# Compressed-key scores in one matmul per tile, and the compressed value product issued last

### What is the reference?

```python
def _masked_softmax(s, mask):
    s = jnp.where(mask, s.astype(jnp.float32), -jnp.inf)
    m = jnp.max(s, axis=-1, keepdims=True)
    m = jnp.where(jnp.isfinite(m), m, 0.0)
    e = jnp.exp(s - m)
    l = jnp.maximum(jnp.sum(e, axis=-1, keepdims=True), TINY)
    return e / l, (m + jnp.log(l))[..., 0]
...
    s = jnp.einsum('bqgre,bige->bqgri', qg, kc) * SCALE
    p_cmp, _ = _masked_softmax(s, (cmp_last[None, :] <= t[:, None])[:, None, None, :])
    o_cmp = jnp.einsum('bqgri,bige->bqgre', p_cmp.astype(vc.dtype), vc)
...
    o = g[..., 0:1] * o_cmp + g[..., 1:2] * o_slc + g[..., 2:3] * o_win
```

### Which lines change?

Each of the eight query tiles of a `c` unit used two matmuls of 64 columns that added up in PSUM; now one matmul has both parts of the keys as its 128 moving columns and writes both results side by side. The scores of a `c` unit are so 1,024 columns wide, and `score_banks` is told so. VectorE adds the first part to the mask, and then the second part to that, in two instructions. In `pv` of the window units the product of the compressed probabilities with their values moves from the first place to the last one of its accumulation.

```diff
@@ score_banks, width
-        return {"c": TILES * NS, "sd": SDW, "sc": NCMP, "sl": PAST, "sw": SWW}[kind]
+        return {"c": 2 * TILES * NS, "sd": SDW, "sc": NCMP, "sl": PAST, "sw": SWW}[kind]
@@ qk, kind "c"
                     for k in range(TILES):
-                        lhs, dst = qT[p % 2][:, k * P:(k + 1) * P], out[:, k * NS:(k + 1) * NS]
-                        nc.tensor.matmul(dst, lhs, kc_AB[:, g, 1, :], start=True, stop=False)
-                        last = nc.tensor.matmul(dst, lhs, kc_AB[:, g, 0, :], start=False, stop=True)
+                        last = nc.tensor.matmul(out[:, 2 * k * NS:2 * (k + 1) * NS], qT[p % 2][:, k * P:(k + 1) * P],
+                                                kc_AB[:, g].rearrange("p a n -> p (a n)"), start=True, stop=True)
                     last.then_inc(s_filled, 1)
@@ pv, kinds "d", "l", "w"
-                    else:
-                        c = UNIT["c", p, 0]
-                        emptied(pe, ("tr", c, 0), ("tr", c, 1))
-                        nc.tensor.matmul(o_ps[:, 0:2 * P], vc_split[:, (p - HB) // RA, :], pc[:, j * P:(j + 2) * P], start=False, stop=False)
                     v = v_held[slot_of(m)]
                     for x, blk in enumerate(blocks):
                         half = slice(x % 2 * E, (x % 2 + 1) * E)
                         last = nc.tensor.matmul(o_ps[half, 0:2 * P], v[:, blk, :], pT[:, n % 2, x, :],
-                                                start=(first and x < 2), stop=(kind != "l" and x >= len(blocks) - 2))
+                                                start=(first and x < 2), stop=(kind == "d" and x >= len(blocks) - 2))
+                    if kind == "w":
+                        c = UNIT["c", p, 0]
+                        emptied(pe, ("tr", c, 0), ("tr", c, 1))
+                        last = nc.tensor.matmul(o_ps[:, 0:2 * P], vc_split[:, (p - HB) // RA, :], pc[:, j * P:(j + 2) * P], start=False, stop=True)
                     last.then_inc(pv_done, 1)
@@ low, kind "c"
-                    ch.step(nc.vector.tensor_tensor(e, src[:, 0:w], masks[:, M_CMP - SEQ:M_CMP - SEQ + w], ALU.add))
+                    parts = src[:, 0:2 * w].rearrange("p (a x n) -> p a x n", x=2, n=NS)
+                    ch.step(nc.vector.tensor_tensor(e3, parts[:, :, 0], masks[:, M_CMP - SEQ:M_CMP - SEQ + w].rearrange("p (a n) -> p a n", n=NS), ALU.add))
+                    ch.step(nc.vector.tensor_tensor(e3, parts[:, :, 1], e3, ALU.add))
                     ch.step(nc.vector.tensor_reduce(c_min[:], e3, AX, ALU.min))
```

### What did one profiled run look like?

How to read it: one execution, slowest core, us unless ns; L and a number is a source line. 1 busy time by engine, 2 the same in 40 slices (tenths; PEclk the granted TensorE clock), 3 DMA queues, 4 the chain that set the end, 5 groups by cost and what they waited for, 6 DMA issues and landing times. The chain is left out here.

```text
span 1945.5 us, 31487 instructions
## 1 busy us (share of the span) xinstructions
PE 1826.0 (94%) x12115; PEld 1539.0 (79%) x12115; DVE 1041.1 (54%) x2536; ACT 755.8 (39%) x1583; POOL 264.0 (14%) x344
## 2 busy tenths in 40 slices
PE   5999998988999889999987999999999999999998
PEld 4777787886777666666656889989989989989987
DVE  5978835335666566666654444344444444444444
ACT  4544433205777556655543233222212212213211
POOL 1000000003444344444430000000000000000000
PEclk8999999998999999999998999999999999999999
DMA  5233233515666322232236221212213113112202
GB/s 187 89 111 130 106 118 105 167 25 136 180 172 165 91 92 89 90 116 85 86 92 201 76 79 61 92 65 74 78 66 107 46 66 108 44 65 92 82 22 97
DMA packets 172107, 192.30 MB, mean 99 GB/s; under 512 B 55334, under 2 KB 138534, under 8 KB 169688
## 3 DMA queue, kind: packets, MB, share of 16 engines
q1 hardware_dynamic: 169618, 175.70, 28.9%
q0 software_dynamic: 2352, 14.73, 2.2%
HBM read 168.72 MB, written 59.81 MB: 117 GB/s over the span
## 5 line engine op out<-in xcount | busy, mean ns | idle before, releaser
L2274 PE MATMUL o_py<-f_h_hi,m_gu_hi 128*128 128x384 f32 (+1 forms) x1056 | 196.7, 328 | 0.5 <-DVE m_gu_lo L2458 0.5
L2274 PE MATMUL o_py<-f_h_lo,m_gu_hi 128*128 128x384 f32 (+1 forms) x1056 | 195.3, 327 | 0.0
L2274 PE MATMUL o_py<-f_h_hi,m_gu_lo 128*128 128x384 f32 (+1 forms) x1056 | 195.3, 327 | 0.0
L1847 DVE CUSTOM_DVE_ANT_0 l_e<-l_s,k_masks 128x1024 f32<-128x1024 f32 (+3 forms) x192 | 138.4, 721 | 103.9 <-PE l_s L1492 101.2
L2274 PEld LDWEIGHTS o_py<-f_h_hi,m_gu_hi 128*128 128x128 f32 x1056 | 176.8, 188 | 10.8 <-issue 8.1
L1792 ACT ACTIVATE l_e<-l_e,l_nmin 128x640 f32<-128x640 f32 (+11 forms) x224 | 169.0, 754 | 33.8 <-DVE l_nmin L1847 32.0
L2274 PEld LDWEIGHTS o_py<-f_h_lo,m_gu_hi 128*128 128x128 f32 x1056 | 176.9, 188 | 0.0
L2274 PEld LDWEIGHTS o_py<-f_h_hi,m_gu_lo 128*128 128x128 f32 x1056 | 176.9, 188 | 0.0
L2509 DVE SCALAR_TENSOR_TENSOR a_kv_nat<-m_ext,m_taps,a_kv_nat 128x384 f32<-128x384 f32 (+1 forms) x66 | 37.9, 574 | 170.5 <-ACT m_ext L2397 157.4
L2396 ACT ACTIVATE a_kv_nat<-o_py,m_taps 128x384 f32<-128x384 f32 (+1 forms) x33 | 21.6, 655 | 272.8 <-PE o_py L2274 272.8
L1532 PE MATMUL l_t<-k_ident,l_e 128*128 128x128 f32 x816 | 123.6, 276 | 0.2 <-DVE l_pT L1844 0.2
(11 more groups left out here) (305 smaller groups left out, 3642.5 us busy)
## 6 DMA issues: line engine op xcount, KB each, us to landing
m_raw_gu<-in_w_gate SPq DMA_DIRECT2D x22, 512.0 KB, 4.0
m_raw_gu<-in_w_up SPq DMA_DIRECT2D x22, 512.0 KB, 5.3
m_raw_d<-in_w_down SPq DMA_DIRECT2D x11, 1024.0 KB, 4.8
k_first<-in_w_in SPq DMA_DIRECT2D x5, 2048.0 KB, 8.2
a_kd_k<-in_state_dil SPq DMA_DIRECT2D x8, 1024.0 KB, 8.2
a_kd_v<-in_state_dil SPq DMA_DIRECT2D x8, 1024.0 KB, 7.9
a_kd_k<-in_cache_slc SPq DMA_DIRECT2D x128, 64.0 KB, 1.9
k_w<-in_w POOLq DMA_DIRECT2D x4, 1024.0 KB, 6.4
```

What stands on the lines that cost most here:

```text
L1847: return nc.vector.tensor_tensor_reduce(out=dst, in0=src, in1=m, scale=1.0, scalar=CLAMP, op0=ALU.add, op1=ALU.min, accum_out=low)
L2274: last = nc.tensor.matmul(bank[q % 2][:, 0:w], ws[k][:, m, c, :], hs[:, c, t0:t0 + w], start=(j == 0 and c == 0), stop=(j == 2 and c == KC ...
```

### How fast was the old version?

| what | us |
|---|---|
| median of 3 executions (1945.65 to 1949.38) | 1948.7 |
| the profiled execution's own time | 1947.66 |
| its span in the profile | 1945.5 |
| TensorE matmuls busy | 1826.0 (94%) |
| TensorE weight loads busy | 1539.0 (79%) |
| VectorE busy | 1041.1 (54%) |
| ScalarE busy | 755.8 (39%) |
| GpSimd busy | 264.0 (14%) |

### What was predicted before the run?

The prediction took a path crossing engines around the compressed unit, TensorE through VectorE and GpSimd, as the bound: about 0.2 us later scores plus 0.7 us for the second add, 8 x 0.9 = 7 us longer, 1956 us, range 1950 to 1960.

### What happened to the run time?

| | before | after |
|---|---|---|
| median of 10 executions, us | 1949.04 (1945.65 to 1951.48) | 1956.72 (1953.06 to 1960.09) |
| span of the profiled execution, us | 1945.5 | 1954.9 |
| TensorE matmuls busy, us | 1826.0 | 1823.2 |
| VectorE busy, us | 1041.1 | 1047.1 |

What follows compares the result with a forecast made beforehand.

Steps and rivals of the forecast that it cites:

- What the eight matmuls are worth: Compressed unit's scores on TensorE: taking out eight of sixteen matmuls, 0.11 us apart, saves about 0.9 us per pass, 7 us in all.
- The bank wait: Compressed scores must wait for the preceding unit's mask, ending 1.05 us after their old start; last starts about 0.2 us later.
- No slack takes it up: Way from the compressed unit's minimum through GpSimd and ScalarE back to its turn on TensorE: moves by the same 0.9 us.
- a second path: Window unit `w7`, which started at 701.07 behind the compressed unit's minimum, now has to wait for it by the bank rule.
- A pass was put at 0.9 us more: Compressed unit's minimum ends about 0.9 us later: scores about 0.2 us later, second add and step 0.7 us more.
- the moved product, put at nothing: Compressed value product, moved last in its accumulation: keeps its cost, as it waited for nothing worth saving.
- eight passes had been counted: All eight passes holding a compressed unit pay 0.9 us each: 8 x 0.9 = 7 us longer.
- nothing later would take the loss up: After these passes: no later wait on a DMA is there to absorb the 7 us.
- The other side: Mask wait and second add fall into TensorE's older work, 7 us of matmuls come off: 1942 us; faster by over 0.2%: 0.09.

### Why was the prediction right?

The kernel took 1956.7 us where 1956 had been predicted, and the mechanism was the predicted one. That the two differ by less than 1 us is in part luck: two smaller errors, named below, nearly cancel. A pass is here one of the eight that hold a unit of the compressed branch; what it takes is read from its period in a trace, at a granted TensorE clock of 1.00.

**The main cause.** Giving the compressed unit's scores 1,024 columns makes it take two of the three score banks, so its matmuls must wait until VectorE has masked the unit before it, which they had not needed to do. With this reservation alone, and the sixteen matmuls as they were, a pass took 45.95 us instead of 44.82: 1.13 us more, which is more than the 0.89 us that halving the matmuls brings when it is done alone. The second add, alone, costs another 0.73 us a pass. The moved product, alone, costs 0.08. 1.13 and 0.73, less 0.89, and 0.08 make 1.05; the pass of the whole change was measured 1.07 us longer, and seven such passes are 7.5 of the 7.7 us between the medians. The price of the reservation rests on one pass, as the clock fell in the other six of that run; each of the others stands in at least six passes.

**What the eight matmuls are worth.** About 0.9 us a pass had been read from their spacing of 0.11 us. With half the matmuls left out and one bank kept, a pass was 0.89 us shorter and the kernel 0.44% faster, at 1941.28 us. So the saving is real, and it is spent on the wait: in the change TensorE stands idle for 0.86 us ahead of the compressed scores and then needs half the time. Matmuls with 64 moving columns followed each other at 0.11 us before, and eight with 128 moving columns were loaded in 0.97 us, the last load 0.19 us long, which is 0.11 us from one to the next too. So the spacing here did not depend on the number of moving columns, and half as many matmuls take half the time. The Trainium skill, "TensorE: Matmul & The Clock Gate", section "LDWEIGHTS (loading the stationary operand)", gives the time of a weight load as its number of columns divided by 1.2 GHz, from which an estimate of 107 ns follows for 128 columns. The spacing of 0.11 us agrees with that figure, though the row of a single load reads 0.19 us; that the loads are what sets the spacing was not tested.

**The bank wait.** The prediction had the scores start 1.05 us later against the mask ahead of them, and the last of them 0.2 us later. That held: they started 1.11 us later, the last of the eight (at 0.11 us from one to the next) 0.2 us later, and VectorE's first add 0.27 us later. The gap of 0.86 us ahead of the compressed scores came in seven of the eight passes, 6.0 us in all, and no wait for VectorE stood there before. The Trainium skill, "Perfetto Trace Analysis", section "Optimization Strategy", says that the same gap repeating on the engine that should be saturated can mean too little SBUF or PSUM for the next tile. This trace is such a case.

**No slack takes it up.** That the way from the unit's minimum through GpSimd and ScalarE back to TensorE, which then transposes the unit's probabilities (its turn), would move as a whole also held. TensorE waited 0.91 us for GpSimd before and 0.91 after, in the second of the eight passes. The first row is that turn in the kernel before, the second one what GpSimd does in the kernel after ahead of the unit's own work:

```profile
706.50 1.06 PE L1538 MATMUL l_t<-k_ident,l_e 128*64 128x128 f32 x8 [0.91 <-POOL l_e L1422]
```

```profile
703.85 1.09 POOL L1439 TENSOR_SCALAR l_e<-l_e,l_rtot,a_gate_p 128x896 f32<-128x896 f32 x1 [2.34 <-DVE l_rtot L1904]
```

From the end of the minimum (701.02 before, 703.68 after) to that turn (706.50 and 709.15) it is 5.48 us before and 5.47 after; it is 5.47 with the banks alone and with half the matmuls, and 5.48 with the add done twice. The way is stiff because of the engines' fixed order: ahead of the compressed unit GpSimd normalises the wide unit before it (the second row), and it waits 2.34 us for a reciprocal that VectorE works out right behind the minimum. What lengthens VectorE's work before the minimum so moves both.

The prediction named a second path besides it, the window unit that now has to wait for the same banks. That wait is there, 6.7 us in eight times, but it is not needed for the loss: with the add done twice and one bank, the window unit started before the minimum was ready, and the passes were 0.73 us longer all the same.

**The terms that were off.** A pass was put at 0.9 us more and took 1.07: the first add came 0.27 us late instead of 0.2, the step between the adds makes the second one 0.73 instead of 0.7, and the moved product, put at nothing, costs 0.06 to 0.08. And eight passes had been counted, where seven pay. In the first pass the compressed scores start about 0.7 us after the mask ahead of them is done in any case (at 652.57, VectorE having read the mask's minimum by 651.89), and VectorE stands idle 2.61 us for them, as the timeline of the kernel before shows:

```profile
651.81 0.08 DVE L1847 DVE_READ_ACCUMULATOR2_ANT l_nmin<- 128x1 f32 x1
...
652.57 0.30 PE L1499 MATMUL l_s<-l_kc_AB,l_qT 128*128 128x64 f32 x1
...
654.58 0.69 DVE L1865 TENSOR_TENSOR l_e<-l_s,k_masks 128x512 f32<-128x512 f32 x1 [2.61 <-PE l_s L1500]
```

There the bank wait is free, and only 0.73 less 0.89 is left: the first pass came out 0.15 us shorter. The two errors nearly cancel, 7 us against 7.7. That nothing later would take the loss up held too: from the last of these passes to the end the kernel took 0.3 us more, not less.

**The other side.** The strongest case against the forecast was that the wait for the mask and the second add would fall into time in which TensorE has older work, for 1942 us. It did not happen. 1941.28 us is what the kernel takes when the matmuls are halved and neither the wait nor the second add is there.

### What carries over to other kernels?

Count the buffers before counting instructions: a wider result that needs a second bank of three turned a unit that could start beside its neighbour into one that waits for it, and that wait cost more than the instructions saved. Work that is handed from a busy engine to a half idle one is not free if the half idle one stands between the two on the path; here 0.73 us on VectorE at 54% load was paid in full. Running each part of a change alone, and reading one regular period of each trace at full clock, gave a sum that closes to 0.02 us, where the executions themselves scatter by several us.

### What was not expected of the hardware?

With the two banks alone, TensorE's granted clock fell in passes in which the kernel before, and the whole change, held 1.00. Windows of that kernel around the third compressed unit:

```profile
745.00:748.20 3.20, 2.33 (x22) 2.21 (x21) 1.21 (x4) 2.67 (x5) 1.19 (x1) 1.00 0.22 62
748.50:750.50 2.00, 2.00 (x10) 0.79 (x9) 1.44 (x6) 0.00 (x0) 0.83 (x1) 0.50 0.16 41
...
752.00:754.00 2.00, 2.00 (x30) 1.71 (x29) 1.86 (x6) 1.92 (x5) 1.00 (x1) 1.00 0.00 0
```

In the first stretch, which holds the idle time ahead of the scores and the sixteen matmuls, TensorE is busy 2.33 of 3.20 us at full clock; in the next, with no idle time, it has 0.50, the lower of its two levels (1.2 of 2.4 GHz), and by 752 us it is back at 1.00. The mean clock of that kernel's four executions was 0.970 to 0.976, against 0.980 to 0.984 for the kernel before, measured beside it. The idle time ahead of the scores is as long in the whole change, 0.86 us, and there the clock stayed at 1.00 in all seven passes. Two other traces show a single such pass, at a mean clock of 0.96: the first one with half the matmuls and the last one with the add done twice, in kernels without that idle time. So in these runs that idle time was neither needed for a fall nor enough for one; what tips the clock was not tried.
